# Transformer layer on 8 cores: the first key group's norms and halves two ticks earlier, and the product of one gate row moved from the last key group into the FFN stage

## The diff under test

- The first two squares (`sq` of blocks 0 and 1) are made by ACT ahead of the halo's high parts, the others of group 1 two ticks earlier, and with them `rs` (tick 4 to 2), `nw` (5 to 3) and `rt` (7 to 5). The loads of tokens 3 and half 2 are issued ahead of weight panel 5.
- `hs`, `hh`, `hw` of halves 2 and 3 move from ticks 7 to 13 to ticks 5 to 10. The loads of halves 4 and 5 move from ticks 11 and 13 to 9 and 12. `h32` of half 5 moves from `base[0]`+8 to `base[0]`+10.
- Row 5 leaves `LATE`: its 8 loads, 8 products, its sum on PE and its two additions are gone from the last key group. In stage 2 the 8 pieces are loaded in pairs behind panels `GATE0`+4, +9, +11 and +13 into two buffers, DVE makes the products in halves of 512 columns at the ends of blocks j = 1 to 4 (`late_rows`), PE sums them behind the first panel of the down projection, and DVE adds the result to the gate row ahead of the last residuals. As the buffers lie where tiles 12 and up of the activations' high part will be, ACT waits there for all 16 products.

```diff
-        for lag, part in enumerate(("hs", "hh", "hw")):
-            for n, first in ((2, 7), (3, 9)):
-                for i, rows in enumerate((range(0, 3), range(3, 6), range(6, 8))):
-                    extra[first + i + lag].append((part, n, rows))
-        loads[11].append(("x", 4))
-        loads[13].append(("x", 5))
-        for n, (t1, h32, hl) in {4: (base[0] + 2, base[0] + 3, base[0] + 6), 5: (base[0] + 6, base[0] + 8, base[0] + 15),
+        blocks = (range(0, 3), range(3, 6), range(6, 8))
+        for part, first, second in (("hs", (5, 5, 6), (6, 7, 8)), ("hh", (6, 6, 7), (8, 8, 9)), ("hw", (7, 7, 8), (9, 9, 10))):
+            for n, ticks in ((2, first), (3, second)):
+                for rows, t in zip(blocks, ticks):
+                    extra[t].append((part, n, rows))
+        loads[9].append(("x", 4))
+        loads[12].append(("x", 5))
+        for n, (t1, h32, hl) in {4: (base[0] + 2, base[0] + 3, base[0] + 6), 5: (base[0] + 6, base[0] + 10, base[0] + 15),
...
-        for g, first in {1: 1, 2: 5, 3: 10, 4: base[0] + 2}.items():
+        self.AHEAD_SQ = 2
+        for g, first in {1: -1, 2: 5, 3: 10, 4: base[0] + 2}.items():
             for i in range(4):
                 b = self.stats[g][0] + i
-                extra[first + i].append(("sq", b))
-                if b + MISC < self.stats[-1][0] + 4:
+                if b >= self.AHEAD_SQ:
+                    extra[first + i].append(("sq", b))
+                if b and b + MISC < self.stats[-1][0] + 4:
                     loads[first + i + 1].append(("st", b + MISC))
...
-        self.rt_at = {7: 1, 12: 2, base[0] + 5: 3, base[0] + 9: 4}
+        self.rt_at = {5: 1, 12: 2, base[0] + 5: 3, base[0] + 9: 4}
...
-        self.LATE = [3, 4, 2, 5]
+        self.LATE = [3, 4, 2]
...
-        for v, first in enumerate((base[0] + 11, base[1] + 7, base[2] + 10, base[3] + 4)):
+        for v, first in enumerate((base[0] + 11, base[1] + 7, base[2] + 10)):
...
+            load_st(3)
+            load_x(2)
             load_raw(5)
-            load_x(2)
             load_x(3)
...
             high_w(2)
+            for b in range(plan.AHEAD_SQ):
+                square(b)
             high_fast(1)
...
+        late_in = [at(f"late_in{s}", [P, D], F32, 164 + 4 * s) for s in range(2)]
+        late = [at(f"late_half{s}", [P, HW], F32, kb) for s, kb in enumerate((62, 196))]
+        LATE_FROM = 12
...
+        LATE_AT = {GATE0 + 4: 0, GATE0 + 9: 2, GATE0 + 11: 4, GATE0 + 13: 6}
...
+                    if n in LATE_AT:
+                        for t in range(LATE_AT[n], LATE_AT[n] + 2):
+                            if t >= 2:
+                                sp.wait_ge(S_["late_acc"], 2 * (t - 1))
+                            sp.dma_start(late_in[t % 2][:, :], d["w_ada"].rearrange("o (p t) n -> p (o t) n", t=DT)[:, t, 5 * D:6 * D])\
+                              .then_inc(late_loaded[t % 2], 16)
...
                 last.then_inc(w_used, 1)
+                pe.wait_ge(S_["late_acc"], 2 * DT)
+                for half in range(2):
+                    bank_read(max(m for m in range(len(products)) if m % NBANK == 2 * NT + half))
+                    nc.tensor.matmul(bank[2 * NT + half][:, :], k.ones[:, :], late[half][:, :], start=True, stop=True)\
+                      .then_inc(S_["late_total"], 1)
...
                         act.wait_ge(S_["tp"], TA + t + 1)
+                        if t >= LATE_FROM:
+                            act.wait_ge(S_["late_acc"], 2 * DT)
...
+                def late_rows(t):
+
+                    dve.wait_ge(late_loaded[t % 2], (t // 2 + 1) * 16)
+                    for half in range(2):
+                        piece = late_in[t % 2][:, half * HW:(half + 1) * HW]
+                        if t == 0:
+                            nc.vector.tensor_scalar(late[half][:, :], piece, k.c_act[:, 0:1], None, ALU.mult).then_inc(S_["late_acc"], 1)
+                        else:
+                            dve.wait_ge(S_["late_acc"], 2 * t - 1 + half)
+                            nc.vector.scalar_tensor_tensor(late[half][:, :], piece, k.c_act[:, t:t + 1], late[half][:, :], ALU.mult, ALU.add)\
+                              .then_inc(S_["late_acc"], 1)
...
                     split(GATE0 + 2 * j + 4)
+                    if 1 <= j <= DT // 2:
+                        late_rows(2 * (j - 1))
+                        late_rows(2 * (j - 1) + 1)
...
                 split(NP)
+                for half in range(2):
+                    row = gate_row[1][:, half * HW:(half + 1) * HW]
+                    dve.wait_ge(S_["late_total"], half + 1)
+                    nc.vector.tensor_tensor(row, bank[2 * NT + half][:, :], row, ALU.add).then_inc(S_["late_row"], 1)
+                dve.wait_ge(S_["late_row"], 2)
```

More of the change, by code:

```diff
@@ L103, in at @@
     def at(self, name, shape, dt, kb):
-        return self.k.nc.alloc_sbuf_tensor_at(name, shape, dt, offset=self.base + kb * 1024)
+        return self.k.nc.alloc_sbuf_tensor_at(name, shape, dt, offset=self.base + int(kb * 1024))
 def wide(job):
@@ L1431, in stage_output @@
         READY = len(ahead.wo_hi)
+        late_in = [at(f"late_in{s}", [P, D], F32, 164 + 4 * s) for s in range(2)]
+        late = [at(f"late_half{s}", [P, HW], F32, kb) for s, kb in enumerate((62, 196))]
+        LATE_FROM = 12
         xn = y
-        ssq, root, inv = (at("o_" + n, [P, 2 * NT], F32, 196 + s) for s, n in enumerate(("ssq", "root", "inv")))
+        ssq, root, inv = (at("o_" + n, [P, 2 * NT], F32, 198 + s / 16) for s, n in enumerate(("ssq", "root", "inv")))
         bank = k.banks("o_bank", NBANK, st)
@@ L1443, in stage_output @@
         BY_POOL = (NM, NM + 1)
+        late_loaded = k.sems("o_late_in", 2)
+        LATE_AT = {GATE0 + 4: 0, GATE0 + 9: 2, GATE0 + 11: 4, GATE0 + 13: 6}
         names = ("y_sq_dve", "y_root", "y_inv", "y_scaled", "tp", "t_hi", "t_lo", "mix", "mixed", "x1",
                  "x_sq", "x_root", "x_inv", "xn", "h_tmp", "ffn", "silu", "gated", "act_hi", "act_lo", "down", "scaled", "x2",
-                 "f_sq", "f_root", "f_inv", "out")
+                 "f_sq", "f_root", "f_inv", "out", "late_acc", "late_total", "late_row")
         S_ = {n: k.sem("o_" + n) for n in names}
```

## The program it belongs to

```
mod = silu(c) @ w_ada + b_ada            # six rows of 1024: shift/scale/gate, mixer and FFN
h   = rmsnorm(x) * (1 + scale_a) + shift_a
q, k, v, forget = split(h @ w_in)        # 8 windowed heads (A), 8 heads with forget bias (B)
y   = [rmsnorm(attn_A), rmsnorm(attn_B)]
x   = x + gate_a * (y @ w_out)
h   = rmsnorm(x) * (1 + scale_f) + shift_f
x   = x + gate_f * ((silu(h @ w_g) * (h @ w_u)) @ w_down)
out = rmsnorm(x) * g_final
```

## Where the time went without the edit

| | us |
|---|---|
| median of 3 runs | 686.22 (685.58 to 688.25) |
| profiled execution, its own time | 686.8 |
| its span on the slowest core (core 4) | 685.0 |
| spans of the 8 cores | 673.1 to 685.0; core 7 is next to the slowest with 684.8 |

### One profiled run, no edit

One profiled execution on the slowest core, in us unless ns is written; L12 is line 12 of the kernel. 1 busy time (PEld: TensorE's weight loads), 2 busy tenths in 40 slices (PEclk: granted clock), 3 DMA queues, 4 the chain that ended last, 5 costly groups with the idle time before them and its releaser, 6 DMA issues. The chain is left out here.

```text
span 685.0 us, 10105 instructions; the slowest of 8 cores (673.1 to 685.0 us)
## 1 busy us (share of the span) xinstructions
PE 595.2 (87%) x3717; PEld 537.7 (78%) x3717; DVE 403.6 (59%) x831; ACT 322.6 (47%) x602; POOL 242.5 (35%) x173
## 2 busy tenths in 40 slices
PE   1548876997998999999998988788799999999995
PEld 1448866987887897988987876667699999998884
DVE  0884479753673468765766654866645555456324
ACT  4026585694772466646445233545424444453311
POOL 3005243247984875657384552405200000000000
PEclk9759786999998999999999998979999999999999
DMA  8988952718488294535454394047645552467301
GB/s 246 329 264 230 331 171 73 298 41 302 171 272 256 60 289 158 197 116 189 127 194 156 114 301 155 0 136 263 216 161 180 177 189 88 161 214 274 125 1 61
DMA packets 46694, 124.79 MB, mean 182 GB/s; under 512 B 3710, under 2 KB 23606, under 8 KB 45494
## 3 DMA queue, kind: packets, MB, share of 16 engines
q1 hardware_dynamic: 46646, 124.15, 54.6%
HBM read 123.02 MB, written 1.11 MB: 181 GB/s over the span
## 5 line engine op out<-in xcount | busy, mean ns | idle before, releaser
L642 POOL TENSOR_TENSOR w_lo<-w_raw,w_hi 128x512 fp32r<-128x512 f32 (+1 forms) x84 | 118.2, 1435 | 182.4 <-ACT w_hi L920 182.4
L85 PE MATMUL p_acc<-h_halves,w_hi 128*128 128x256 f32 (+1 forms) x232 | 84.6, 365 | 8.3 <-DVE v_b L1344 5.0
L85 PE MATMUL p_acc<-w_hi,h_halves 128*128 128x264 f32 (+2 forms) x272 | 82.2, 302 | 8.5 <-DVE q_b L1341 4.7
L85 PE MATMUL o_bank<-o_hi,in_t_hi 128*128 128x384 f32 (+1 forms) x256 | 84.9, 332 | 4.6 <-DVE in_t_lo L1790 4.6
L1745 DVE TENSOR_TENSOR o_lo<-o_raw,o_hi 128x3072 fp32r<-128x3072 f32 (+2 forms) x22 | 67.4, 3064 | 36.1 <-ACT o_hi L1651 36.1
L86 PE MATMUL o_bank<-o_lo,in_t_hi 128*128 128x384 f32 (+1 forms) x256 | 83.1, 325 | 0.0
L87 PE MATMUL o_bank<-o_hi,in_t_lo 128*128 128x384 f32 (+1 forms) x256 | 83.1, 325 | 0.0
L86 PE MATMUL p_acc<-h_halves,w_hi 128*128 128x256 f32 (+1 forms) x232 | 80.5, 347 | 0.0
L87 PE MATMUL p_acc<-h_halves,w_lo 128*128 128x256 f32 (+1 forms) x232 | 80.2, 346 | 0.0
L86 PE MATMUL p_acc<-w_lo,h_halves 128*128 128x264 f32 (+2 forms) x272 | 79.0, 290 | 0.0
L87 PE MATMUL p_acc<-w_hi,h_halves 128*128 128x264 f32 (+2 forms) x272 | 78.7, 289 | 0.0
(11 more groups left out here) (200 smaller groups left out, 1314.9 us busy)
## 6 DMA issues: line engine op xcount, KB each, us to landing
o_raw<-in_w_gate_up SPq DMA_DIRECT2D x12, 1536.0 KB, 7.7
w_raw<-in_w_pan SPq DMA_DIRECT2D x34, 512.0 KB, 5.6
tokens<-in_w_ada SPq DMA_DIRECT2D x32, 512.0 KB, 7.4
bias<-nf_rows SPq DMA_DIRECT2D x24, 512.0 KB, 7.9
o_raw<-in_w_down SPq DMA_DIRECT2D x7, 1536.0 KB, 8.2
x_half<-in_x_half SPq DMA_DIRECT2D x9, 1024.0 KB, 8.0
ada<-in_w_ada SPq DMA_DIRECT2D x16, 512.0 KB, 14.3
tokens<-in_x_tok SPq DMA_DIRECT2D x16, 512.0 KB, 9.0
```

The costliest lines, as they stand in the source:

```text
L85: nc.tensor.matmul(out, a_hi, b_hi, start=first, stop=False)
L642: last = nc.gpsimd.tensor_tensor(w_lo[:, slot, rows, 0:w], raw_part(n)[:, rows, :], f32(w_hi[:, slot, rows, 0:w]), ALU.subtract)
```

## Expected

PE was taken as the bound, with four stalls and the low clock behind them. In us, -6.1 + 0.7 - 7.5 + 1.7 + 0.3 = -10.9 took the median from 686.2 to 675.3, range 666 to 682.

## On the chip

Change in run time: -1.5%.

| | before | changed |
|---|---|---|
| median, us | 686.22 (685.58 to 688.25, 5 executions) | 677.74 (674.34 to 689.73, 5 executions) |
| ratio to before | | 0.9854, interval 0.9821 to 0.9887 |
| profiled execution, span of the slowest core | 685.0 (core 4) | 675.9 (core 2) |
| spans of the 8 cores | 673.1 to 685.0 | 665.8 to 675.9 |

The forecast was 675.3 with a range of 666 to 682; 10.9 less than before. A ratio compares a kernel with executions of the kernel before that ran beside it (they took 685 to 692), and a gain in us is that share of 686.22. By the ratio the gain here is 10.0 (7.8 to 12.3), by the median of all five 8.5.

The account below looks back on a forecast made before the run.

Parts of the forecast that it names:

- The rival of the slower side: FFN: late loads land 14.3 us after issue, PE slips in three blocks, losing 15.6, to 690.9 us; chance 0.04.
- Early part: Early ticks to the first masked unit: first value job 6.1 us earlier, 0.7 lost behind the mask's stall.
- The low clock and stall of the first value job: Before 117.08: the 4.67 us stall goes, the job starts 3.7 earlier, and high clock saves another 2.4.
- The rival that priced this port: Ticks 9 and 10: moved tiles beside POOL's low parts delay `add_parts` by 5.4 us; early part gains nothing, 680.7; chance 0.12.
- Mask: First masked unit, near 170: PE arrives 4.9 us earlier but waits for the mask's load; no gain, 0.7 lost.
- the 4.9: First masked unit: PE's earlier arrival in us, taken as no gain; upper bound, kept in a rival of chance 0.20.
- The 0.7 lost: Behind the new stall at the first masked unit: 0.7 us lost to PE's low clock.
- Last key group: Before and in `k320`'s group: stall, low clock and row sum go; 8.5 us on core 4, 7.5 taken.
- the sum that it counted as 1.7: Last key group: PE's sum of the moved row goes, 1.7 us less there.
- The reading that the banks' order lets PE wait for the wrong job: Before `k320`: three banks in order make PE wait for the last value job; without two row sums, an earlier job.
- Stage 2: PE's two added float32 products cost 1.7 us; DVE's 16 half products in the FFN cost 0.3.

Follow-up runs that it names:

- The quarters: The changed kernel with each of GpSimd's two 7 us low parts in stage 2 (first gate and up panel) cut into four instructions; 673.00 us in one execution.

## Review

### Why the prediction was right, and which sizes were off

*The number.* The total came as forecast, 10.0 against 10.9, but an interval from 7.8 to 12.3 does not test terms of 0.3 to 7.5; the stages and the experiments do. The lower end of the range, 666, is not what its words say: with all of the bounds for the better (4.0 at tick 10, 5.6 at the mask, 1.0 in the last key group, 2.0 in stage 2) it would be 662.7.

*Right in place.* Every mechanism of the sum is in the trace. On core 4, which the sum was worked out for, the first value job was expected at 113.4 and stands at 113.63; the stall before the first masked unit at about 5 near 170, and stands at 5.41 before 170.52; the key pair right behind its transposes, as it does. That the first value job agrees to 0.2 is partly luck: on core 4 its start lies between 112.1 and 113.6 in seven executions with this code, and between 114.5 and 119.4 in four with the old. In block 3 of the FFN the forecast had products to 549.9, low part to 550.3 and PE's need at 552.29. PE is 11.6 earlier there (540.70), so these are 538.3 and 538.7; the trace has 538.11 and 538.78, and PE does not wait. The rival of the slower side was real too: pieces issued one panel later cost 9.8 us in the FFN (15.6 were reckoned), with the mechanism as described.

*Early part* (-6.1 + 0.7, expected 5.4). Alone it gave 7.5 (3.7 to 11.2). At the mark near 258 it gave 5.1 on core 4 (261.0 to 255.9), 3.7 in the mean of that execution, and 5.9 by the four executions on either side, so the size was about right. The low clock and stall of the first value job went as forecast. Two of its lines were mis-sized. I took the `hs` of half 2 as free in DVE's idle time; in tick 5 six of them take 5.21 with POOL's low part beside them (three took 1.26 alone), though this held up nothing that the band's load would not have held up as well. And the products of tick 10 came 0.8 later on core 4, but 1.7 in the mean (103.0 over seven executions with this code, 101.3 over four with the old), not 1.0: the six `hw` of tick 9, 5.94 in all, stand before `add_parts` beside POOL. The experiment with `hw` later shows this term by itself: 5.5 us at tick 10 on core 4, 4.7 in the mean, and about 4 us of time. The rival that priced this port (680.7) had the mechanism right: its six tiles at 1.1 are 6.6, and they took 5.94. It fell by its own "against": the five `hs` and three `hw` that stood there before had paid for the port as well, 3.47 here and 3.35 in the earlier trace rows, so the products came 1.7 later in the mean and not 5.4. Before the change, core 4:

```profile
94.46 3.47 DVE L1075 SCALAR_TENSOR_TENSOR x_half<-x_half,a_mix,rstd_rows 128x256 f32<-128x256 f32 x5
```

The Trainium skill, SBUF — State Buffer, section "Who interferes with whom", has the rule that a VectorE instruction with two SBUF inputs contends with a GpSimd instruction that reads SBUF; the trace agrees, with up to 1.53 for a tile beside POOL against 0.47 alone.

*Mask.* The stall moved to the mask's load, as forecast, and the 4.9 was not kept: with half 5's `h32` moved back the mark stays within the spread of the changed kernel's code. The 0.7 lost is not shown by a run of its own. On core 4 PE is at 0.50 from 170.5 to 175.4 behind the new stall and was so from 163.8 to 166.9 behind the old one; at half speed the 1.8 us more are worth 0.9, an estimate.

*Last key group* (-7.5). It gave 7.9 in the mean, 6.3 to 9.4 by core; the sum that it counted as 1.7 took 1.88 in the earlier trace rows. The reading that the banks' order lets PE wait for the wrong job was right but half of it: DVE's products are the other half, and taking away either alone clears the stall but for 0.6.

*Stage 2* (+1.7 + 0.3). Measured 1.8 and 0.3; the 0.3 is not told from nothing, as the FFN takes 121.1 to 122.0 in kernels with the late row (its pieces in time) and 121.5 to 121.7 in those without. What I left out is the output projection, 1.1 in the mean and 2.9 on core 4. That is more than the whole difference there, 9.8 found for 10.9 expected; the last key group's 9.4 instead of 7.5 made up for 1.9 of it. The scaling of the first token block ends when POOL's first low part ends (457.29 + 6.77 = 464.06; the scaling runs from 459.27 to 464.62, and the same instruction takes 0.75 for the second block). How long PE waits goes with when the gate panel's load lets ACT and then POOL start, and this differs by core and execution: before, ACT waits 3.6 to 4.6 for that load on the four slow cores and PE then 1.8 to 2.8, and 1.0 to 2.5 and 0 to 0.8 on the other four; after, PE waits 0.3 to 3.6. The quarters take the wait away. The Trainium skill states in the same section that `tensor_scalar` can enter a two-port mode, and that of such an instruction and a GpSimd instruction the one that issues first holds the shared ports for its whole length while the other waits; the trace agrees, with 5.35 against 0.75, but no run shows the mode. Without the quarters the stretch takes 41.2 to 42.1 in the eight profiled kernels with the row moved and 40.6 to 41.2 in the four without, so the loss is nearer 0.6 than 1.1; why the cores arrive in a worse moment stays open.

### What to carry to other kernels

Where a ring of buffers goes round in a written order, look for what holds the entry that the next user waits for, and remove either the late work or the entry: one was enough here. A removed stall is worth its length and the low clock behind it, but only up to the next load that was issued by the clock of the program and not by need; look for that load first, then move it. Put VectorE work with two SBUF operands where GpSimd is idle, and cut long GpSimd instructions into pieces where VectorE has something urgent.

### What the runs showed of the hardware

Neighbouring cores trade time. In 23 executions of the kernel before, the two cores of a pair (0 and 1, 2 and 3, and so on) differ by 9.2 us in the mean, and cores two apart (0 and 2, 1 and 3, and so on) by 5.1; in one, the pairs stand at 678.3 and 686.0, 685.0 and 674.0, 670.6 and 680.5, 673.2 and 683.4. Which of the two is slow changes from run to run. In the changed kernel the figures are 6.4 and 3.3. Of the slow cores of the profiled execution before (0, 2, 4 and 7) three have PE's stall in tick 6 (1.0 to 2.2), behind the band bias's load; of the others one has it, with 0.5. So a single profiled core shows a start that the next execution may give to its neighbour. What the two share was not measured.

A VectorE tile that starts while GpSimd is inside an instruction ends when that instruction has ended, however much of it was left; the price is the rest of the GpSimd instruction and not a factor. In the profiled execution before, 74 tiles of `hs` and `hw` on the eight cores start inside one of POOL's instructions between 66 and 125 us: each ends 0.28 to 0.29 after that instruction, having taken 0.81 to 1.55. The 147 that meet none take 0.47 or 0.48.
